# A top-2-of-8 expert feed-forward on one core: rows fetched and results put back by indirect transfers, the last expert by itself

**Profile.** One profiled execution on the slowest core, in us unless ns is written; L12 is line 12 of the kernel. 1 busy time (PEld: TensorE's weight loads), 2 busy tenths in 40 slices (PEclk: granted clock), 3 DMA queues, 4 the chain that ended last, 5 costly groups with the idle time before them and its releaser, 6 DMA issues.

```text
span 1419.8 us, 20331 instructions
## 1 busy us (share of the span) xinstructions
PE 1331.9 (94%) x6688; PEld 1062.7 (75%) x6688; DVE 1063.3 (75%) x1428; ACT 887.2 (62%) x1362; POOL 15.5 (1%) x23
## 2 busy tenths in 40 slices
PE   5999879999989998689999999999999999999995
PEld 1886667687769767478888788788788888887883
DVE  4654664444455356789899898998998998989987
ACT  2645543333435564467778777777777777777774
POOL 0000000000000000000000000000000000000000
PEclk9999999999999987699999999999999999999997
DMA  9966645867635561259899898999998998989970
GB/s 369 387 228 268 241 135 175 333 230 296 227 131 184 193 249 38 81 231 362 338 350 374 331 355 342 364 352 344 353 363 343 345 373 334 355 343 363 353 284 30
DMA packets 59116, 402.70 MB, mean 284 GB/s; under 512 B 6592, under 2 KB 8896, under 8 KB 11840
## 3 DMA queue, kind: packets, MB, share of 16 engines
q1 hardware_dynamic: 59072, 402.12, 74.6%
HBM read 400.26 MB, written 1.84 MB: 283 GB/s over the span
## 4 chain that ended last, share of the span: by engine, by line
PE 86%; DVE 5%; issue 3%; ACT 3%; DMA 2%; SPq 0%; DVEq 0%; POOL 0%; ACTq 0%; POOLq 0%
PE bank L1358 24%; PE bank L1360 24%; PE bank L1359 24%; PE bank L1376 3%; PE bank L1697 2%; PE bank L1472 2%; PE bank L1410 2%; PE bank L1606 2%; DMA raw<-in_w_static 2%; DVE w_lo L463 1%; PE bank L1501 1%; ACT w_hi L457 1%; PE bank L1485 1%; PE bank L1709 1%; PE bank L1710 1%
## 5 line engine op out<-in xcount | busy, mean ns | idle before, releaser
L463 DVE TENSOR_TENSOR w_lo<-raw,w_hi 128x1024 fp32r<-128x1024 f32 (+2 forms) x666 | 768.7, 1206 | 121.7 <-ACT w_hi L457 115.4
L457 ACT ACTIVATE w_hi<-raw 128x1024 fp32r<-128x1024 f32 (+2 forms) x666 | 653.1, 1041 | 67.7 <-PE bank L1360 66.7
L1358 PE MATMUL bank<-w_hi,xg_hi 128*128 128x512 f32 x704 | 283.7, 403 | 3.8 <-DVE xg_lo L1299 3.8
L1360 PE MATMUL bank<-w_hi,xg_lo 128*128 128x512 f32 x704 | 276.0, 392 | 0.0
L1359 PE MATMUL bank<-w_lo,xg_hi 128*128 128x512 f32 x704 | 275.0, 391 | 0.0
L1358 PE MATMUL bank<-w_hi,TH 128*128 128x512 f32 (+2 forms) x400 | 157.4, 393 | 3.7 <-ACT TH L637 2.0
L1358 PEld LDWEIGHTS bank<-w_hi,xg_hi 128*128 128x128 f32 x704 | 132.6, 188 | 28.5 <-issue 4.0
L1360 PE MATMUL bank<-w_hi,TL 128*128 128x512 f32 (+2 forms) x400 | 153.9, 385 | 0.0
L1359 PE MATMUL bank<-w_lo,TH 128*128 128x512 f32 (+2 forms) x400 | 153.8, 385 | 0.0
L1360 PEld LDWEIGHTS bank<-w_hi,xg_lo 128*128 128x128 f32 x704 | 132.4, 188 | 28.6
L1359 PEld LDWEIGHTS bank<-w_lo,xg_hi 128*128 128x128 f32 x704 | 133.0, 189 | 25.1
(11 more groups left out here) (262 smaller groups left out, 1263.3 us busy)
## 6 DMA issues: line engine op xcount, KB each, us to landing
raw<-in_w_moe SPq DMA_DIRECT2D x266, 1024.0 KB, 4.8
raw<-in_w_static SPq DMA_DIRECT2D x103, 1024.0 KB, 6.3
raw<-in_w_static SPq DMA_DIRECT2D x8, 576.0 KB, 7.0
raw<-in_w_static SPq DMA_DIRECT2D x4, 768.0 KB, 15.9
x<-in_x SPq DMA_DIRECT2D x1, 1024.0 KB, 7.6
gate_a<-in_b_ada SPq DMA_DIRECT2D x2, 512.0 KB, 8.7
gate_f<-in_b_ada SPq DMA_DIRECT2D x2, 512.0 KB, 6.8
out<-xn SPq DMA_DIRECT2D x2, 512.0 KB, 2.7
```

The costliest lines, as they stand in the source:

```text
L457: nc.scalar.activation(w_hi[:, u.hi_slot, hs], raw[:, u.slot, cs], ACT.Copy).then_inc(hi_ready, 1)
L463: nc.vector.tensor_tensor(w_lo[:, u.slot, cs], raw[:, u.slot, cs], w_hi[:, u.hi_slot, hs].bitcast(F32), ALU.subtract).then_inc(lo_ready, 1)
L1358: nc.tensor.matmul(dst, hi, wh, start=first, stop=False)
L1360: return nc.tensor.matmul(dst, lo, wh, start=False, stop=last)
```

**Starting point.**

- median of 3 runs: 1419.78 us (1418.34 to 1422.09)
- profiled execution, its own time: 1421.59 us
- its span in the trace: 1419.8 us
- TensorE matmul (PE) busy: 1331.9 us, 94%
- TensorE weight load (PEld) busy: 1062.7 us, 75%
- VectorE (DVE) busy: 1063.3 us, 75%
- ScalarE (ACT) busy: 887.2 us, 62%
- GpSimd (POOL) busy: 15.5 us, 1%
- moved by DMA: 402.70 MB, mean 284 GB/s
- chain that ended last: PE 86%, DVE 5%, issue 3%, ACT 3%, DMA 2%
- one `w_lo` half unit on DVE (666 in all): 1206 ns mean

**Computes.**

```python
def swiglu(h, w1, w3, w2):
    return (jax.nn.silu(h @ w1) * (h @ w3)) @ w2

def moe_ffn(h, w_router, w1, w3, w2):
    logits = (h @ w_router).astype(jnp.float32)
    top_v, top_i = lax.top_k(logits, TOP_K)              # 2 of 8
    top_w = jax.nn.softmax(top_v, axis=-1)
    gates = jnp.sum(jax.nn.one_hot(top_i, N_EXPERTS, dtype=jnp.float32) * top_w[..., None], axis=-2)
    y = jnp.zeros_like(h)
    for e in range(N_EXPERTS):
        y = y + gates[..., e:e + 1].astype(h.dtype) * swiglu(h, w1[e], w3[e], w2[e])
    return y
# after it: x = x + (1.0 + gt_f) * y;  return rms_norm(x, g_final)
```

**Patch.**

- Layer 1's normed rows are stored once to a memory tensor `xn_scr`. For each next pass TensorE makes, with five small matmuls, the token number of each slot (`row_of`) and the row where each slot's result belongs (`home_of`); GpSimd fetches the 128 rows of 4 KB by an indirect transfer into `rows`, and TensorE turns them with 8 transposes in block 8.
- A pass's result is copied from its two banks to `y` by ScalarE at the start of the next pass, and GpSimd puts it, by an indirect transfer, into `y_scr` (512 rows, one for each token and choice, plus 128 for empty slots). `y_scr` is filled with zeros in the dense stage.
- The last pass has its own copy of the code: no fetch for a next pass and no splitting of next units. In it the four tiles of `y_scr` are loaded, and VectorE multiplies each by its weight and the gate row and adds it to x, in blocks 6 to 9 (8 operations of 128x1024).
- Only the last pass's own result is scattered by one-hot products; it is scaled and added to x bank by bank, with the squares of the final norm bank by bank, and the two halves of the output are scaled by different engines.
- `moe_out` with its zeroing, and the loop's scatter, gather and additions, are gone; the first gather and the token table of the last pass remain.

```diff
+                if name == ("A", 2):
+                    for a in range(2 * TILES):
+                        sp.dma_start(y_scr[a * P:(a + 1) * P, :].rearrange("p (b c) -> p b c", c=P),
+                                     const("mask")[:, P:2 * P].unsqueeze(1).to_broadcast([P, KC, P])).then_inc(y_zeroed, 16)
...
+            def expert_units(p, expert, last=False):
                 for r in range(UPP):
+                    if last and r in (12, 14, 16, 18):
+                        if r == 12:
+                            sp.wait_ge(xn_stored, 16)
+                            sp.wait_ge(y_written, p * 16 + 16)
+                        a = (r - 12) // 2
+                        sp.dma_start(results[:, a, :], y_scr[a * P:(a + 1) * P, :]).then_inc(results_in, 16)
...
+            expert_units(n_last, expert, last=True)
...
+                    def write_results(p):
+                        pool.wait_ge(y_ready, p * 2 + 2)
+                        pool.wait_ge(home_ready, p + 1)
+                        pool.wait_ge(pool_turn, p * 2 + 1)
+                        nc.gpsimd.tensor_tensor(spare[:], neg_half[:, 0:2], neg_half[:, 0:2], ALU.mult).then_inc(pool_turn, 1)
+                        nc.gpsimd.indirect_dma_start(y_scr, bass.IndirectOffsetOnAxis(ap=home_of[:], axis=0), y[:], None).then_inc(y_written, 16)
+                    with pool.Fori(0, n_last) as p:
+                        write_results(p)
+                        pool.wait_ge(index_ready, p + 2)
+                        pool.wait_ge(gathered, p * 2 + 2)
+                        pool.wait_ge(pool_turn, p * 2 + 2)
+                        nc.gpsimd.tensor_tensor(spare[:], neg_half[:, 0:2], neg_half[:, 0:2], ALU.mult).then_inc(pool_turn, 1)
+                        nc.gpsimd.indirect_dma_start(rows[:], None, xn_scr, bass.IndirectOffsetOnAxis(ap=row_of[:], axis=0)).then_inc(rows_in, 16)
+                    write_results(n_last)
+                    pool.wait_ge(moe_in_x, 3)
...
+                    nc.scalar.dma_start(xn_scr.rearrange("(t p) n -> p t n", p=P), xn[:]).then_inc(xn_stored, 16)
...
+                act.wait_ge(unit_done, p * (2 * UPP) + done_of[-1])
+                act.wait_ge(home_ready, p + 1)
+                for b in range(2):
+                    nc.scalar.activation(y[:, b * NB:(b + 1) * NB], bank[b], ACT.Copy).then_inc(y_ready, 1)
...
-                act_hi(act, Unit(UPP, p))
+                if not last:
+                    act_hi(act, Unit(UPP, p))
                 aT_hi_part(BLOCKS - 1, 1, base_h)
-                act_hi(act, Unit(UPP + 1, p))
-                act.wait_ge(unit_done, Unit(ffn_index[("C", BLOCKS - 1)], p).done)
-                for b in range(2):
-                    nc.scalar.activation(y_hi[:, b * NB:(b + 1) * NB], bank[b], ACT.Copy).then_inc(y_hi_ready, 1)
-            for t in range(TILES):
-                act.wait_ge(moe_in_x, t + 1)
-                ins = nc.scalar.activation(xn[:, t, :], x[:, t, :], ACT.Square, accum_out=ssq[:, rms[("final", 1)], t:t + 1])
+                if not last:
+                    act_hi(act, Unit(UPP + 1, p))
+            with act.Fori(0, n_last) as p:
+                one_pass(p, False)
+            one_pass(n_last, True)
+            act.wait_ge(unit_done, Unit(ffn_index[("C", BLOCKS - 1)], n_last).done)
+            for b in range(2):
+                nc.scalar.activation(y_hi[:, b * NB:(b + 1) * NB], bank[b], ACT.Copy).then_inc(y_hi_ready, 1)
+            for i in range(4):
+                t, half = i // 2, i % 2
+                act.wait_ge(moe_in_x, i + 1)
+                cs = slice(half * NB, (half + 1) * NB)
+                ins = nc.scalar.activation(results[:, 2 + t, cs], x[:, t, cs], ACT.Square, scale=D ** -0.5,
+                                           accum_out=ssq[:, rms[("final", 1)], 2 * half + t:2 * half + t + 1])
             ins.then_inc(ssq_ready, 1)
+            act.wait_ge(g_scaled, 1)
+            act.wait_ge(rstd_ready, rms[("final", 1)] + 1)
+            nc.scalar.activation(xn[:, 1, :], xn[:, 1, :], ACT.Copy, scale=rstd[:, rms[("final", 1)], 1:2]).then_inc(out_act, 1)
...
-                ins.then_inc(slots_built, 1)
+                nc.vector.tensor_scalar(token_col[:, :, 1:2], second_t[:, :, bass.ds(p, 1)], float(SEQ), -2.0 * SEQ, ALU.mult, ALU.add)
+                nc.vector.tensor_scalar(token_col[:, :, 2:3], pos_t[:, :, bass.ds(p, 1)], -1.0, None, ALU.mult).then_inc(slots_built, 1)
             build_slots(0)
+            nc.vector.tensor_copy(token_col[:, :, 0], col("token")).then_inc(token_cols, 1)
+            nc.vector.tensor_copy(slot_base[:], col("slot_base")).then_inc(token_cols, 1)
+            nc.vector.tensor_tensor(home_of[:], col("slot_base")[:, 0:1], col("slot_base")[:, 1:2], ALU.add).then_inc(home_ready, 1)
+            nc.vector.tensor_copy(row_of[:], col("token")[:, 0:1]).then_inc(index_ready, 1)
...
+            def take_results(a):
+                k, t = a // TILES, a % TILES
+                dve.wait_ge(results_in, 16 * (a + 1))
+                link(nc.vector.scalar_tensor_tensor(results[:, a, :], results[:, a, :], top_w[:, t, 2 + k:3 + k], gate_f[:], ALU.mult, ALU.mult))
+                mark(nc.vector.tensor_tensor(x[:, t, :], x[:, t, :], results[:, a, :], ALU.add))
...
-                    if j in (2, 3):
-                        add_results(p, 2 * j - 4, 2 * j - 2)
                     act_part(j, 1, base_s)
                     if ffn_index[("B", j)] + 3 < UPP:
                         dve_lo(dve, Unit(ffn_index[("B", j)] + 3, p))
                     if j and ffn_index[("C", j - 1)] + 3 < UPP:
                         dve_lo(dve, Unit(ffn_index[("C", j - 1)] + 3, p))
-                    if j == 5:
+                    if not last and j == 5:
                         dve.wait_ge(token_filled, p + 1)
+                        dve.wait_ge(y_written, p * 16 + 16)
+                        nc.vector.tensor_reduce(home_f[:], bank[7][:, SEQ:SEQ + 3], AX.X, ALU.add).then_inc(home_sum, 1)
+                        dve.wait_ge(home_sum, p + 1)
+                        nc.vector.tensor_copy(home_of[:], home_f[:]).then_inc(home_ready, 1)
                         build_slots(p + 1)
-                split_gathered(p + 1)
+                    if not last and j == 6:
+                        dve.wait_ge(indexed, p + 1)
+                        nc.vector.tensor_copy(row_of[:], bank[7][:, SEQ + 4:SEQ + 5]).then_inc(index_ready, 1)
+                    if last and 6 <= j < 10:
+                        take_results(j - 6)
+                if not last:
+                    split_gathered(p + 1)
                 aT_lo_part(BLOCKS - 1, 1, base_h)
-                for r in range(2):
-                    dve_lo(dve, Unit(UPP + r, p))
-                for b in range(2):
-                    dve.wait_ge(y_hi_ready, p * 2 + (b + 3))
-                    cs = slice(b * NB, (b + 1) * NB)
-                    nc.vector.tensor_tensor(y_lo[:, cs], bank[b], y_hi[:, cs].bitcast(F32), ALU.subtract).then_inc(y_lo_ready, 1)
-            add_results(n_pass, 0, 4)
-            dve.wait_ge(moe_added, n_pass * 4 + 4)
-            for t in range(TILES):
-                link(nc.vector.tensor_tensor(moe_out[:, t, :], moe_out[:, t, :], gate_f[:], ALU.mult))
-                nc.vector.tensor_tensor(x[:, t, :], x[:, t, :], moe_out[:, t, :], ALU.add).then_inc(moe_in_x, 1)
+                if not last:
+                    for r in range(2):
+                        dve_lo(dve, Unit(UPP + r, p))
+            with dve.Fori(0, n_last) as p:
+                one_pass(p, False)
+            one_pass(n_last, True)
+            for b in range(2):
+                dve.wait_ge(y_hi_ready, b + 1)
+                cs = slice(b * NB, (b + 1) * NB)
+                nc.vector.tensor_tensor(y_lo[:, cs], bank[b], y_hi[:, cs].bitcast(F32), ALU.subtract).then_inc(y_lo_ready, 1)
+            dve.wait_ge(dve_step, steps_done[0])
+            for i in range(5):
+                if i < 4:
+                    t, cs = i // 2, slice((i % 2) * NB, (i % 2 + 1) * NB)
+                    dve.wait_ge(scattered, i + 1)
+                    if i >= 2:
+                        dve.wait_ge(moe_in_x, i - 1)
+                    nc.vector.scalar_tensor_tensor(tmp[:, i % 2, :], bank[5 + i % 3], gate_t[:, t, bass.ds(n_pass, 1)], gate_f[:, cs],
+                                                   ALU.mult, ALU.mult).then_inc(tail_scaled, 1)
+                if i:
+                    t, cs = (i - 1) // 2, slice(((i - 1) % 2) * NB, ((i - 1) % 2 + 1) * NB)
+                    dve.wait_ge(tail_scaled, i)
+                    nc.vector.tensor_tensor(x[:, t, cs], x[:, t, cs], tmp[:, (i - 1) % 2, :], ALU.add).then_inc(moe_in_x, 1)
+            dve.wait_ge(gate_a_row, 48)
+            dve.wait_ge(moe_in_x, 4)
+            late_mean("final", 1)
+            nc.vector.tensor_tensor(xn[:, 1, :], x[:, 1, :], gate_a[:], ALU.mult).then_inc(g_scaled, 1)
             r = rms[("final", 1)]
             dve.wait_ge(rstd_ready, r + 1)
```

(123 more changed lines are left out.)

10 lines of the change are left out of this document (2 added, 8 removed).

**Effect.** The kernel needs nearly the same time, 0.45% less.

The changed kernel takes 1413.04 us (median of 5 runs, 1411.7 to 1414.55) against 1419.78 us before (1418.34 to 1422.09, 5 runs too). The ratio is 0.9955, 95% interval 0.994 to 0.9971: 6.7 us faster, where 29 were predicted. The profiled execution took 1414.55 us, its span is 1412.7 us.

A forecast was written before the change was run, and what follows sets the result against it. The prediction took TensorE to set the pace of the expert stage. Its terms, -30.5 (passes) - 4.5 (end) + 4 (last pass's additions) + 2 (ahead of the loop), gave -29 us, or 1391 us, 8 times in 10 between 1381 and 1404.

The forecast's parts named there:

- Gather and scatter leave the passes, transposes come: 3.7 us in each of seven passes: Expert passes on TensorE: gather 2.70 us and scatter 1.8 us go, transposes 0.6 us and tiny matmuls about 0.3 us come.
- VectorE stays just below TensorE: Expert passes: VectorE loses about 3 us of additions a pass and stays just below TensorE, which sets the pace.
- The last pass loses its gather and scatter, 4.5 us, and VectorE's additions there cost 4: Last pass: 4.5 us leave TensorE; 8 added VectorE operations, 9.9 us in four blocks, cost TensorE 4 us.
- 2 us lost ahead of the loop: Before the expert loop: small VectorE operations and the store of the rows lie on the chain, costing 2 us.
- The end is 4.5 us shorter: Kernel end: scatter started bank by bank, without two idle units, last scaling shared by two engines; 4.5 us saved.
- The rival, memory traffic at its limit of 350 GB/s: Expert passes: memory traffic already limits, a pass takes 101 us instead of 98.6, kernel about 1435 us; no own chance given.

**Why the prediction was wrong.**

**The main cause.** The prediction summed what leaves TensorE and took the price of all that stays, 3168 products of 128x512 in the expert stage, as it was (0.23 us). The change also adds five columns to a table of constants. That moves all tiles behind it by 32 bytes, among them the stationary tiles of those products, while the moving tiles stay. Each product then starts 233.2 ns after the one ahead of it, not 227.6 ns. A pass of 396 products takes 96.85 us, not 94.85, and the kernel takes 21 us more than with the old spacing. In the two profiles (spans of 1412.7 and 1391.2 us) 15.2 us of that lie in the first seven passes and 1.3 in the last, where VectorE holds TensorE up anyway. The other 4.9 lie ahead of the expert loop: about 1.5 are the 250 or so dense products at 6 ns more, the rest isn't explained by the tiles, and the granted clock up to there was 0.92 in the one and 0.94 in the other. The proof is the changed kernel with 224 unused bytes behind that table, and nothing else different: 1392.04 us against 1413.04. The counterproof is the kernel before with 32 unused bytes there: 1438.53 us against 1418.69.

| stationary tiles moved, against the moving ones | kernel | spacing, ns | pass, us | time, us |
|---|---|---|---|---|
| 0 | before | 227.6 | 98.40 | 1418.69 |
| 0, all tiles by 32 together | before | 228 | 98.54 | 1418.27 |
| 0, all tiles by 128 together | before | 228 | 98.47 | 1416.89 |
| 32 | before | 233.1 | 100.39 | 1438.53 |
| 32 (up-projections), 64 (down-projections) | before | 233.0 | 100.39 | 1435.03 |
| 32 | changed | 233.2 | 96.85 | 1413.04 |
| 64 | changed | 233.4 | 96.90 | 1412.03 |
| 128 | changed | 232.5 | 96.62 | 1407.58 |
| 256 | changed | 227.6 | 94.85 | 1392.04 |

(1418.69 is the kernel before beside the runs with 32 and 64 bytes. It took 1418.46 beside those with 128 and 256, 1419.37 beside those with all tiles together, and 1419.78 beside the change itself.) For these products the distance between the stationary tiles and the moving ones counts, and of the shifts tried only 0 and 256 are fast. In the kernel before all these distances happen to be multiples of 256 bytes. The shifts moved `w_hi` and `w_lo` only together with all the other tiles ahead of the table. One reading of the distance, as that of each product's own two tiles, doesn't hold everywhere: in the kernel before with 32 unused bytes, the scatter products of `token_of` (one-hot, stationary) and `y_lo`, which both moved by 32, are still followed after 230 to 235 ns, not 226 or 227. They alternate with products of `token_of` and `y_hi`, which stayed, and no run separates a product from its neighbours.

Why the distance matters is not shown. While one product streams its moving tile, the weights of the next are loaded (TensorE's weight loads are busy 73% of the span beside matmuls busy 94%), so both tiles are read at the same time; a conflict between the two reads would fit, but no run here sees inside. The Trainium skill, TensorE: Matmul & The Clock Gate, section Step-by-step: what each phase is for, says that loading the next weights takes no SBUF bandwidth from the running matmul. By that the two reads don't disturb each other; here the spacing differs by 2.5% with the distance of the two tiles alone, and the measurement decides. Other engines and transfers are not what slows the products: in the last 2.7 us of the last pass no transfer runs, VectorE and ScalarE are idle, and the spacing is still 233 ns in the changed kernel and 227 ns in the one with 224 unused bytes. The Trainium skill, SBUF — State Buffer, section SBUF: two separate sides, has TensorE never wait on another engine for SBUF, and this stretch agrees.

**The steps, one by one,** by the changed kernel with 224 unused bytes, whose products have the old price of 227.6 ns:

- *Gather and scatter leave the passes, transposes come: 3.7 us in each of seven passes.* Right: 98.40 to 94.85 is 3.55 us.
- *VectorE stays just below TensorE.* Right for seven passes: TensorE is busy 99.55 of 100 us, VectorE 91.77.
- *The last pass loses its gather and scatter, 4.5 us, and VectorE's additions there cost 4.* Mis-sized together: the last pass, from its first to its last product, did not become 0.5 us shorter but 1.0 us longer (98.17 to 99.15).
  Priced alone, with the products at 233 ns, the pass without the additions is 5.5 us shorter (100.48 to 94.95). With them VectorE is the limit there: in the changed kernel it is busy 39.69 of 40 us from 1350 us on, TensorE 36.38, and the chain of waits runs through VectorE.
- *2 us lost ahead of the loop.* Not seen: its first product starts at 609.1 us, before at 610.5. The granted clock up to there was 0.94 and 0.93, so a small loss may hide behind it.
- *The end is 4.5 us shorter.* Mis-sized, 3.2: from the start of the last down product to the end it was 20.8 us and is 17.6. The final norm still passes through GpSimd, 1.06 us of issue and 1.69 us in the chain.
- *The rival, memory traffic at its limit of 350 GB/s.* Wrong: with the old spacing of products the kernel moves 376 GB/s. The Trainium skill, DMA: Bandwidth & Descriptors, section Where 436 GB/s comes from, puts a core's share of the memory at about 358 GB/s and has it bind transfers from memory; this kernel, on one core, moved more, 376 GB/s over 100 us.

So the step that failed is the assumption that products which the change leaves alone keep their price: the sum has no term for it, and it cost about 18 of the 21 us (15.2 + 1.3 + 1.5). The sum for the work itself came out (-28.5 us in the spans, 1419.8 to 1391.2, for -29 predicted), but in part by luck. The part ahead of the loop came out 3.4 us better than predicted, and the seven passes (24.9 us gained for 25.9), the last pass (1.5 us) and the end (1.3 us) worse by 3.8 us together.

**What to carry to other kernels.**

When a change moves the allocation, compare the spacing of the untouched matmuls before and after; a step of 6 ns on three thousand of them costs 18 us and hides most of a gain. Where such a step shows, pad behind the tile that grew so that the distances between stationary and moving tiles are again what they were by 256 bytes (0 and 256 were the fast ones here), and check it after each change of a small tile between them. A shift of one kernel by unused bytes is a cheap control that separates the place of the tiles from the work.

**What the runs showed of the hardware.**

- A stream of 128x512 float32r products, each with its own 128x128 weights, runs at 227 to 228 ns a product when the stationary tiles lie 0 or 256 bytes from where they lay in the kernel before, against the moving ones, at 233 ns for 32 and 64, and at 232.5 ns for 128, with the granted clock at 1.00 in all. Other distances and other types weren't tried.
- The slower spacing needs no other engine and no transfer: it is 233 ns also in 2.7 us in which both VectorE and ScalarE are busy 0.00 us and nothing is moved, and 227 ns in the same stretch with 256 bytes.
- Between slow products a product whose two tiles moved together by 32 bytes is slow as well (230 to 235 ns to the next start).
- The address alone, at equal distances, made no difference to the time: 1418.27 and 1416.89 us with everything 32 and 128 bytes further, 1419.37 us for the kernel before beside them.
- In the page the effect is small enough to pass by: the durations of the products grow from 389 to 395 ns, and the busy share of TensorE stays at 94%.
